# Identity products on TensorE ahead of its waits, in a hybrid encoder layer on eight cores

## Chip, cores, metric

The kernel runs on the 8 cores of one Trainium2 chip: two dies, cores 0 to 3 and 4 to 7. Each core has TensorE (PE; its weight loads are shown as PEld), VectorE (DVE), ScalarE (ACT), GpSimd (POOL) and a queue of transfers on SyncE (SP). The metric is the device time in microseconds of the slowest core.

## The reference

One layer on a sequence of 1024 tokens of width 1024:

```
x <- LN1(alpha*x + 1/2 * SwiGLU_a(x))
x <- LN2(alpha*x + W_out[ sig(G_dn) * P_dn(GatedDeltaNet(x)) + sig(G_pool) * P_pool(MultiScalePool(x)) ])
x <- LN3(alpha*x + CrossAttn(x, LN_mem(mem)))
x <- LN4(alpha*x + 1/2 * SwiGLU_b(x))
```

`mem` holds 256 tokens. SwiGLU has a hidden width of 2816. The delta net has 4 heads of 128 and is causal in chunks; the cross-attention has 4 heads of 256.

## The kernel before

The work is in tiles of 128 tokens. Every core runs all 8 tiles through the first SwiGLU, the first normalisation and the mixer's scan, with its input rotated so that the tile whose output it owns (`OWN`) is the last; a mask clears tiles that come later in the sequence. Everything behind the scan is done for the own tile alone.

Each engine has its own instruction stream, written out by hand in a block of its own, and semaphores join them; nothing reorders them. A `pe.wait_ge(...)` in the source becomes a wait of the next TensorE instruction. TensorE's stream has these stages:

1. **Memory.** `transposes("mem", ...)` turns the normalised memory MEMX (L616), ScalarE and VectorE split the result into high and low halves MTh and MTl, and 8 units (`unit`, `split_product`, L574 to L576) make keys and values. Each product of split operands is three matmuls. The input's transposes (L616 with X) stand between the units.
2. **First SwiGLU.** 11 pairs of 256 hidden columns (`PAIRS`): four units each, then `down`.
3. **First normalisation**, `down_and_norm`: for tile i the down product (two `down_tile` calls), which VectorE adds to X (L1578), and three tiles later (`LAG`) the turn of tile i-3. It works in PSUM banks 4 to 7 in turn; a product waits until VectorE has read the bank (`tile_read`). From i = 8 on `first_unit` brings in parts of the next projection, in bank 0 and 1.
4. **Projections and scan**, with parts of other products in between (`fill`, L811); the scan's products are `product` (L741) and its transposes `flip` (L736).
5. **Own tile.** The turn of ON once `o_gated` is there, which ScalarE copies to OT; the delta-net branch (L935); `turn` (L916) of MERGED; the mix product (L927); `turn` of the normalised X7 (`x2_t_ps`); queries (L950); scores (L960); `turn` of PROBS; attention (L969); the output product `xa_wo` in three passes (L983 to L985, `three_passes`); `turn` of X7 again (`x3_t_ps`); then the second SwiGLU (`gate_up`, `turn_hidden`, `down_block`). Between these VectorE does the normalisations (`residual_norm`; its last step, L1867, releases `norm_done`).

Weights of stage 5 come through a ring of buffers (`RING`); ScalarE and VectorE split each block into halves WHI and RING_R (L1320, L1882), at most two blocks ahead of TensorE's use.

`ident` is the 128x128 identity in fp32, the first part of MASK. It is loaded by the fifth transfer of SyncE, after both tiles of mem and the two vectors of its normalisation; the first TensorE instruction waits for it (`mask_in`). Both `ident` and X are fp32, not split; in the trace one call of `mm` on fp32 operands appears as two records, a transpose as one.

Of the kernel before, what the change touches and what calls it, by code (L numbers as in the profile page):

```python
# [19 lines left out]
P = 128  # L20
# [179 lines left out]
def build(nc, a):  # L200
    with ExitStack() as ctx:
# [158 lines left out]
        ident = MASK[:, M_ID, :]  # L360
# [207 lines left out]
        def _(pe):  # L568
            mm = nc.tensor.matmul

            def split_product(out, terms):

                for i, (lh, ll, rh, rl) in enumerate(terms):
                    mm(out, lh, rh, start=(i == 0), stop=False)  # L574
                    mm(out, lh, rl, start=False, stop=False)  # L575
                    last = mm(out, ll, rh, start=False, stop=(i == len(terms) - 1))  # L576
                return last
# [32 lines left out]
            def transposes(name, t, src):  # L610
                for g in range(2):
                    q = turned_tile(name, t, g)
                    pe.wait_ge(tile_read, q + 1)
                    for k in range(4):
                        c = 4 * g + k
                        last = nc.tensor.transpose(PS[:, 4 + q % 4, k * P:(k + 1) * P],  # L616
                                                   src[:, t, c * P:(c + 1) * P], ident)
                    last.then_inc(tile_ready, 1)
# [14 lines left out]
            def down_and_norm(m, ready):  # L633

                name = "ln1"
                pe.wait_ge(dw_lo, m + 2)
                lag = LAG[name]
                share = -(-48 // (lag + 1))
                for i in range(NT + lag):
                    if i < NT:  # L640
                        if i % 4 == 0:
                            ready(i // 4)
                        for n in range(2):
                            q = sum_tile(name, i, n)
                            pe.wait_ge(tile_read, q + 1)
                            down_tile(i, n, q)
                    else:
                        if i == NT:
                            slot_ready(S_QKV)
                            turned(name, 3)  # L650
                            pe.wait_ge(unit_read, U_QKV + 1)
                        first_unit((i - NT) * share, share)
                    if i >= lag:
                        pe.wait_ge(ln_done, LN_BASE[name] + i - lag + 1)
                        transposes(name, i - lag, X)
                first_unit(lag * share, 48 - lag * share)
                turned(name, NT - 1)


            pe.wait_ge(mask_in, 16)  # L660
            for t in range(MT):
                pe.wait_ge(ln_done, LN_BASE["mem"] + t + 1)
                transposes("mem", t, MEMX)
            turned("mem", MT - 1)
            for s in range(8):
                pe.wait_ge(kw_lo, s + 1)
# [232 lines left out]
            for n in range(NT - 2, NT):  # L899
                for stage in range(3):  # L900
                    scan_stage(n, stage)
                    fill_at(LAST_POINT + 3 * (n - OWN + 1) + stage)
            pe.wait_ge(sem("o_gated"), 1)
            flip(7, of(ON), "oT_ps")


            def block_arrived(b):
# [25 lines left out]
            for n in range(2):  # L933
# [2 lines left out]
                              start=(h == 0), stop=(h == HEADS - 1))  # L936
                last.then_inc(sem("dn_ready"), 1)
            flat = lambda t: t[:, :, :].rearrange("p k t -> p (k t)")
            turn(flat(MERGED), lambda i: pe.wait_ge(sem("merged"), i + 1), 2, "merged_t_ps")
            own_product(B_MIX, MT_, lambda i: pe.wait_ge(sem("merged_t"), i + 1), 4, "mix_ready")  # L940
            turn(X7, lambda i: pe.wait_ge(sem("norm_done"), i + 1), 2, "x2_t_ps")


# [12 lines left out]
            for n in range(2):  # L956
                pe.wait_ge(sem("q_t"), n + 1)
                for h in (2 * n, 2 * n + 1):
                    for c in range(2):
                        last = mm(PS[:, 4 + n, h % 2 * N_MEM:(h % 2 + 1) * N_MEM], QXT[:, 2 * h + c, :],  # L960
                                  mem_keys[:, 2 * h + c, :], start=(c == 0), stop=(c == 1))
                last.then_inc(sem("scores"), 1)
            turn(flat(PROBS), lambda i: pe.wait_ge(sem("probs"), i + 1), 2, "probs_t_ps")
            for n in range(2):
                pe.wait_ge(sem("probs_t"), n + 1)
# [21 lines left out]
            for n in range(2):  # L987
                for s in range(2):
                    if n == 0:
                        pe.wait_ge(sem("attended_lo"), s + 1)  # L990
                    hi, lo = split_half(n, s)
                    for k in range(4):
                        f = 4 * s + k
                        last = three_passes(PS[:, 4 + n, :], OXTh[:, f, :], OXTl[:, f, :], hi[:, k, :], lo[:, k, :],
                                            f == 0, f == KD - 1)
                    last.then_inc(sem("block_half"), 1)
            turn(X7, lambda i: pe.wait_ge(sem("norm_done"), 2 + i + 1), 2, "x3_t_ps")


# [971 lines left out]
```

## Time and profile before

| | |
|---|---|
| device time, three runs | 1351.95, 1376.09, 1480.74 us; median 1376.09 |
| profiled execution, span of the slowest core (core 2) | 1349.1 us; 2.85 below the lowest time (its own device time is not listed apart) |
| spans of the eight cores | 1332.8 to 1349.1 us |
| busy on core 2: PE, PEld, DVE, ACT, POOL | 1290.2, 1072.4, 502.4, 366.2, 363.3 us |
| PE records | 6494 |

The busy time is the union of an engine's instructions. PEclk in the windows is the granted share of TensorE's full clock: 1.00 is 2.4 GHz, 0.50 is 1.2 GHz. Before the first entry of its record, at 28.5 us on core 2, it prints 1.00 whatever the clock was; there the spacing of matmuls tells it.

### The profile page before, as it was taken

What the parts mean: (1) busy time and instruction counts of PE and PEld (TensorE: products, weight loads), DVE (VectorE), ACT (ScalarE), POOL (GpSimd) and SP (SyncE); (2) the same over time, 40 slices, a digit from 0 to 9 for tenths busy, and PEclk for the clock granted to TensorE, in tenths of its full rate; (3) what the DMA queues carried; (4) which work ended last, traced back from release to release, by engine and by line L of the source; (5) the groups of instructions that cost most, each with busy time, mean ns of one, the idle gap of its engine ahead of it and who ended that gap; (6) DMA issues with size and microseconds to landing.
All of it is one profiled execution on the core that took longest, in us unless ns stands there. A gap on an engine that the chain in (4) does not pass through costs nothing.

```text
span 1349.1 us, 15081 instructions; the slowest of 8 cores (1332.8 to 1349.1 us)
## 1 busy us (share of the span) xinstructions
PE 1290.2 (96%) x6494; PEld 1072.4 (79%) x6494; DVE 502.4 (37%) x768; ACT 366.2 (27%) x544; POOL 363.3 (27%) x208
## 2 busy tenths in 40 slices
PE   4998999999999999999999989999999999897997
PEld 4987888888888888888888867688898886386886
DVE  4511212122221213130303077356345343236998
ACT  2523020202111111111111124244433321044654
POOL 0024231313132322323232355213112101003453
PEclk9998999999999999999999989999999999877888
DMA  9752121213030303030312101121632122997990
GB/s 272 236 159 73 32 63 32 63 31 82 13 86 9 94 0 94 1 94 8 86 29 65 32 0 33 32 63 42 218 108 79 63 63 65 322 257 240 288 301 38
DMA packets 110850, 130.50 MB, mean 97 GB/s; under 512 B 4672, under 2 KB 88256, under 8 KB 110656
## 3 DMA queue, kind: packets, MB, share of 16 engines
q1 hardware_dynamic: 109120, 127.45, 32.9%
q10 hardware_dynamic: 1664, 2.10, 0.4%
q8 instruction: 51, 0.84, 0.3%
q14 instruction: 15, 0.12, 0.0%
HBM read 126.91 MB, written 2.62 MB: 96 GB/s over the span
## 4 chain that ended last, share of the span: by engine, by line
PE 88%; DVE 7%; DMA 2%; ACT 1%; SPq 1%; issue 1%; POOL 1%; DVEq 0%; ACTq 0%
PE PS L574 20%; PE PS L575 20%; PE PS L576 20%; PE PS L811 3%; PE PS L865 3%; PE PS L877 3%; PE PS L983 3%; PE PS L985 3%; PE PS L984 3%; PE PS L741 3%; PE PS L736 2%; PE PS L950 1%; PE PS L927 1%; DMA GUraw<-in_xa_wk 1%; DMA DWraw<-in_ffn_w_down 1%; DVE X L1550 1%
## 5 line engine op out<-in xcount | busy, mean ns | idle before, releaser
L574 PE MATMUL PS<-XTh,GUh 128*128 128x512 f32 x816 | 319.3, 391 | 4.4 <-DVE H L1639 3.4
L575 PE MATMUL PS<-XTl,GUh 128*128 128x512 f32 x816 | 318.5, 390 | 0.0
L576 PE MATMUL PS<-XTh,GUl 128*128 128x512 f32 x816 | 318.4, 390 | 0.0
L1639 DVE SCALAR_TENSOR_TENSOR H<-SIG,PS 128x512 f32<-128x512 f32 x44 | 30.3, 688 | 470.2 <-ACT SIG L1128 470.2
L574 PEld LDWEIGHTS PS<-XTh,GUh 128*128 128x128 f32 x816 | 153.9, 189 | 37.3 <-issue 5.0
L576 PEld LDWEIGHTS PS<-XTh,GUl 128*128 128x128 f32 x816 | 153.8, 188 | 32.2
L575 PEld LDWEIGHTS PS<-XTl,GUh 128*128 128x128 f32 x816 | 153.9, 189 | 31.8
L1363 POOL TENSOR_TENSOR GUl<-GUraw,GUh 128x2048 fp32r<-128x2048 f32 x26 | 119.6, 4600 | 121.4 <-ACT GUh L1052 121.4
L574 PE MATMUL PS<-DWh,HTh 128*128 128x512 f32 x352 | 139.2, 395 | 4.3 <-DVE X L1578 4.3
L1373 POOL TENSOR_TENSOR HTl<-H,HTh 128x512 fp32r<-128x512 f32 x44 | 56.8, 1291 | 316.4 <-ACT HTh L1130 316.4
L576 PE MATMUL PS<-DWh,HTl 128*128 128x512 f32 x352 | 138.6, 394 | 0.0
L575 PE MATMUL PS<-DWl,HTh 128*128 128x512 f32 x352 | 138.5, 393 | 0.0
L1593 DVE TENSOR_TENSOR X<-X,PS 128x512 f32<-128x512 f32 x144 | 99.0, 687 | 91.2 <-PE PS L576 90.8
L1128 ACT ACTIVATE SIG<-PS 128x512 f32<-128x512 f32 x44 | 26.3, 598 | 356.4 <-PE PS L576 356.4
L1882 DVE TENSOR_TENSOR RING_R<-RING,WHI 128x2048 fp32r<-128x2048 f32 (+1 forms) x37 | 98.7, 2714 | 11.4 <-ACT WHI L1320 11.4
L1368 POOL TENSOR_TENSOR DWl<-DWraw,DWh 128x2048 fp32r<-128x2048 f32 x11 | 50.4, 4584 | 162.8 <-ACT DWh L1057 162.8
L574 PEld LDWEIGHTS PS<-DWh,HTh 128*128 128x128 f32 x352 | 67.0, 190 | 19.3 <-DVE X L1578 4.3
L1512 POOL TENSOR_TENSOR RING_R<-RING,WHI 128x1024 fp32r<-128x1024 f32 x18 | 55.4, 3077 | 95.0 <-ACT WHI L1320 95.0
L576 PEld LDWEIGHTS PS<-DWh,HTl 128*128 128x128 f32 x352 | 67.0, 190 | 14.2
L575 PEld LDWEIGHTS PS<-DWl,HTh 128*128 128x128 f32 x352 | 67.1, 191 | 13.9
L1057 ACT ACTIVATE DWh<-DWraw 128x2048 fp32r<-128x2048 f32 x11 | 21.1, 1916 | 191.9 <-PE PS L576 180.3
L1320 ACT ACTIVATE WHI<-RING 128x2048 fp32r<-128x2048 f32 x37 | 69.0, 1913 | 6.5 <-PE PS L985 6.5
(262 smaller groups left out, 1760.8 us busy)
## 6 DMA issues: line engine op xcount, KB each, us to landing
RING<-in_w_in SPq DMA_DIRECT2D x6, 2048.0 KB, 14.3
GUraw<-in_ffn_w_gate SPq DMA_DIRECT2D x22, 512.0 KB, 4.0
GUraw<-in_ffn_w_up SPq DMA_DIRECT2D x22, 512.0 KB, 5.3
DWraw<-in_ffn_w_down SPq DMA_DIRECT2D x22, 512.0 KB, 8.0
RING<-in_ffn_w_gate SPq DMA_DIRECT2D x11, 1024.0 KB, 13.8
RING<-in_ffn_w_up SPq DMA_DIRECT2D x11, 1024.0 KB, 15.8
RING<-in_ffn_w_down SPq DMA_DIRECT2D x5, 2048.0 KB, 17.1
X<-in_x SPq DMA_DIRECT2D x4, 1024.0 KB, 15.0
```

Of the source, the lines that this page charges most:

```text
L574: mm(out, lh, rh, start=(i == 0), stop=False)
L575: mm(out, lh, rl, start=False, stop=False)
L576: last = mm(out, ll, rh, start=False, stop=(i == len(terms) - 1))
L741: last = mm(PS[:, bank, h * P:(h + 1) * P], lhsT(h), rhs(h), start=True, stop=True)
L811: last = mm(out, lhsT, rhs, start=start, stop=stop)
L1320: op(WHI[i % 2][s][:, 0:n], RING[BUF[b]][:, s * 2048:s * 2048 + n], ACT.Copy)\
L1363: tt(GUl[:, par, :, :], GUraw[:, :, :], GUh[:, par, :, :].bitcast(F32), ALU.subtract)\
L1368: tt(DWl[:, :, :], DWraw[:, :, :], DWh[:, :, :].bitcast(F32), ALU.subtract).then_inc(dw_lo, 1)
L1373: tt(HTl[to], H32[:, i % 2, :], HTh[to].bitcast(F32), ALU.subtract).then_inc(h_lo, 1)
L1512: tt(RING_R[buf][:, r], RING[buf][:, r], WHI[i % 2][1][:, n // 2:n].bitcast(F32), ALU.subtract)\
L1593: ins = v.tensor_tensor(x, x, PS[:, 4 + q % 4, :], ALU.add)
L1882: v.tensor_tensor(RING_R[buf][:, r], RING[buf][:, r], WHI[i % 2][s][:, 0:n].bitcast(F32), ALU.subtract).then_inc(sem("block_lo"), 1)
```

## The change

A helper `spin(bank, calls)` multiplies the identity by the identity, `calls` times, into the first 128 columns of a PSUM bank that nobody reads then. No semaphore is attached. It stands at ten places of TensorE's stream, ahead of a wait each time: 6 calls before the first turn of the memory and 14 after it; in the first normalisation 5, 4, 3, 2 and 1 calls before the down products of tiles 3 to 7; 10 before the turn of ON and 3 after it; 3 before the turn of MERGED, 14 before that of x2, 5 before that of PROBS and 22 before that of x3. That makes 92 calls. Nothing is removed, and no other engine's stream changes.

```diff
+            def spin(bank, calls):
+
+                for _ in range(calls):
+                    mm(PS[:, bank, 0:P], ident, ident, start=True, stop=True)
...
                     if i < NT:
                         if i % 4 == 0:
                             ready(i // 4)
+                        if i >= 3:
+                            spin(0, 8 - i)
                         for n in range(2):
                             q = sum_tile(name, i, n)
...
             pe.wait_ge(mask_in, 16)
+            spin(0, 6)
             for t in range(MT):
                 pe.wait_ge(ln_done, LN_BASE["mem"] + t + 1)
                 transposes("mem", t, MEMX)
+            spin(0, 14)
             turned("mem", MT - 1)
...
+            spin(2, 10)
             pe.wait_ge(sem("o_gated"), 1)
             flip(7, of(ON), "oT_ps")
+            spin(2, 3)
...
+            spin(6, 3)
             turn(flat(MERGED), lambda i: pe.wait_ge(sem("merged"), i + 1), 2, "merged_t_ps")
             own_product(B_MIX, MT_, lambda i: pe.wait_ge(sem("merged_t"), i + 1), 4, "mix_ready")
+            spin(6, 14)
             turn(X7, lambda i: pe.wait_ge(sem("norm_done"), i + 1), 2, "x2_t_ps")
...
+            spin(6, 5)
             turn(flat(PROBS), lambda i: pe.wait_ge(sem("probs"), i + 1), 2, "probs_t_ps")
...
+            spin(6, 22)
             turn(X7, lambda i: pe.wait_ge(sem("norm_done"), 2 + i + 1), 2, "x3_t_ps")
```

TensorE's stream at the start of the program, before the change; MASK is the identity, MEMX the memory, MTh its turned high half:

```order
1 L616 MATMUL PS<-MASK,MEMX 128x128 [waits tile_read,ln_done,mask_in]
2 L616 MATMUL PS<-MASK,MEMX 128x128 x3
3 L616 MATMUL PS<-MASK,MEMX 128x128 [waits tile_read]
4 L616 MATMUL PS<-MASK,MEMX 128x128 x3
5 L616 MATMUL PS<-MASK,MEMX 128x128 [waits tile_read,ln_done]
6 L616 MATMUL PS<-MASK,MEMX 128x128 x3
7 L616 MATMUL PS<-MASK,MEMX 128x128 [waits tile_read]
8 L616 MATMUL PS<-MASK,MEMX 128x128 x3
9 L574 MATMUL PS<-MTh,GUh 128x256 [waits unit_read,kw_lo,tile_read]
```

And with the change (the source lines below the new helper are five further down):

```order
1 L574 MATMUL PS<-MASK 128x128 [waits mask_in]
2 L574 MATMUL PS<-MASK 128x128 x5
3 L621 MATMUL PS<-MASK,MEMX 128x128 [waits tile_read,ln_done]
4 L621 MATMUL PS<-MASK,MEMX 128x128 x3
5 L621 MATMUL PS<-MASK,MEMX 128x128 [waits tile_read]
6 L621 MATMUL PS<-MASK,MEMX 128x128 x3
7 L621 MATMUL PS<-MASK,MEMX 128x128 [waits tile_read,ln_done]
8 L621 MATMUL PS<-MASK,MEMX 128x128 x3
9 L621 MATMUL PS<-MASK,MEMX 128x128 [waits tile_read]
10 L621 MATMUL PS<-MASK,MEMX 128x128 x3
11 L574 MATMUL PS<-MASK 128x128 x14
12 L579 MATMUL PS<-MTh,GUh 128x256 [waits unit_read,kw_lo,tile_read]
```

The six calls now carry the wait for the identity, and the first turn stands behind them; the 14 calls stand ahead of the first unit.

TensorE's stream around the turn of ON in the own tile, before:

```order
4598 L811 MATMUL PS<-RING_164,PFEAT 128x512 [waits block_in2,fill_read]
4599 L811 MATMUL PS<-RING_164,PFEAT 128x512 x3
4600 L736 MATMUL PS<-MASK,ON 128x128 [waits o_gated]
4601 L736 MATMUL PS<-MASK,ON 128x128 x3
4602 L935 MATMUL PS<-RING_165,OT 128x512 [waits block_in3,oT,fill_read]
4603 L935 MATMUL PS<-RING_165,OT 128x512 x7
```

And with the change:

```order
4607 L820 MATMUL PS<-RING_164,PFEAT 128x512 [waits block_in2,fill_read]
4608 L820 MATMUL PS<-RING_164,PFEAT 128x512 x3
4609 L574 MATMUL PS<-MASK 128x128 x10
4610 L745 MATMUL PS<-MASK,ON 128x128 [waits o_gated]
4611 L745 MATMUL PS<-MASK,ON 128x128 x3
4612 L574 MATMUL PS<-MASK 128x128 x3
4613 L946 MATMUL PS<-RING_165,OT 128x512 [waits block_in3,oT,fill_read]
4614 L946 MATMUL PS<-RING_165,OT 128x512 x7
4615 L574 MATMUL PS<-MASK 128x128 x3
```

Ten calls stand between the last products of the scan's fills and the wait for `o_gated`, three ahead of the wait for `oT`, and three behind the branch product, ahead of `merged`.

TensorE's stream from the output product to the second SwiGLU, before:

```order
4683 L985 MATMUL PS<-WHI_195,OXTl 128x512
4684 L916 MATMUL PS<-MASK,X 128x128 [waits norm_done]
4685 L916 MATMUL PS<-MASK,X 128x128 x3
4686 L916 MATMUL PS<-MASK,X 128x128 [waits norm_done]
4687 L916 MATMUL PS<-MASK,X 128x128 x3
4688 L983 MATMUL PS<-WHI_192,XT3h 128x512 [waits block_lo,x3_lo]
```

And with the change:

```order
4697 L999 MATMUL PS<-WHI_195,OXTl 128x512
4698 L574 MATMUL PS<-MASK 128x128 x22
4699 L927 MATMUL PS<-MASK,X 128x128 [waits norm_done]
4700 L927 MATMUL PS<-MASK,X 128x128 x3
4701 L927 MATMUL PS<-MASK,X 128x128 [waits norm_done]
4702 L927 MATMUL PS<-MASK,X 128x128 x3
4703 L997 MATMUL PS<-WHI_192,XT3h 128x512 [waits block_lo,x3_lo]
```

The 22 calls follow the last product of `xa_wo` directly, ahead of the first wait for `norm_done`.

## Rows read from the trace of the kernel before

**Rows 1.** The page's part 4: engines on the chain that ended last

```profile
PE 88%; DVE 7%; DMA 2%; ACT 1%; SPq 1%; issue 1%; POOL 1%; DVEq 0%; ACTq 0%
```

**Rows 2.** Cores: span, mean granted clock

```profile
core 2: 1349.1 us, clock 0.965
...
core 5: 1337.3 us, clock 0.985
```

**Rows 3.** TensorE's waits on core 2: total us, times, longest

```profile
PE PS L916 <- DVE X L1867: 10.6, 2, 6.6
...
PE PS L574 <- DVE X L1578: 4.3, 4, 2.1
...
PE PS L736 <- DVE ON L1835: 2.8, 1, 2.8
...
PE PS L916 <- DVE PROBS L1899: 2.0, 2, 1.6
PE PS L916 <- DVE MERGED L1845: 1.1, 1, 1.1
...
PE PS L935 <- issue: 0.8, 1, 0.8
```

**Rows 4.** Timeline of core 2, start and first normalisation: start, us, engine

```profile
2.59 0.51 SPq L449 DMA_DIRECT2D MASK<-in_masks  x1
...
13.27 3.65 PE L616 MATMUL PS<-MASK,MEMX 128*128 128x128 f32 x16 [13.27 <-DVE MEMX L1620]
...
16.77 1.91 ACT L1089 ACTIVATE GUh<-GUraw 128x2048 fp32r<-128x2048 f32 x1 [0.93 <-DMA GUraw<-in_xa_wk]
...
22.26 0.58 PE L574 MATMUL PS<-MTh,GUh 128*128 128x256 f32 x1 [5.34 <-DVE MTl L1562]
...
22.64 0.41 PE L575 MATMUL PS<-MTl,GUh 128*128 128x256 f32 x1
...
22.85 0.41 PE L576 MATMUL PS<-MTh,GUl 128*128 128x256 f32 x1
...
28.79 0.28 PE L575 MATMUL PS<-MTl,GUh 128*128 128x256 f32 x1
28.91 0.28 PE L576 MATMUL PS<-MTh,GUl 128*128 128x256 f32 x1
...
800.55 0.77 PE L574 MATMUL PS<-DWh,HTh 128*128 128x512 f32 x1 [0.87 <-DVE X L1578]
```

**Rows 5.** Transfers issued in 0 to 30, core 2; last column us to landing

```profile
MASK<-in_masks SPq DMA_DIRECT2D x1, 64.0 KB, 9.5
```

**Rows 6.** The chain, core 2, 1129 to 1160: start, us, what

```profile
1137.97 0.89 PE PS L741 x8
```

**Rows 7.** Windows, core 2: PE, PEld, DVE, ACT, POOL busy, PEclk, DMA share, GB/s

```profile
793.10:796.50 3.40, 3.40 (x10) 2.63 (x9) 3.33 (x7) 0.56 (x2) 1.82 (x2) 0.50 0.00 0
799.90:806.70 6.80, 6.15 (x17) 4.91 (x18) 6.18 (x12) 3.45 (x4) 5.63 (x4) 0.50 0.00 0
1148.00:1154.90 6.90, 6.08 (x11) 2.61 (x10) 0.00 (x0) 0.69 (x1) 0.00 (x0) 0.51 0.99 287
1182.20:1185.60 3.40, 3.40 (x17) 3.15 (x16) 0.20 (x1) 3.10 (x4) 0.00 (x0) 0.50 0.97 176
1186.00:1200.00 14.00, 14.00 (x107) 14.00 (x107) 7.20 (x3) 3.56 (x3) 2.67 (x1) 0.81 0.92 235
1230.00:1240.20 10.20, 7.31 (x21) 5.75 (x22) 7.66 (x6) 2.48 (x3) 1.73 (x1) 0.50 0.93 293
1240.30:1250.00 9.70, 9.70 (x40) 8.03 (x39) 4.67 (x3) 4.16 (x4) 2.41 (x1) 0.81 0.38 93
```

**Rows 8.** Timeline of core 5: memory turns; turn of x3

```profile
14.08 3.35 PE L616 MATMUL PS<-MASK,MEMX 128*128 128x128 f32 x16 [14.08 <-DVE MEMX L1620]
...
1225.24 1.11 PE L916 MATMUL PS<-MASK,X 128*128 128x128 f32 x4 [7.42 <-DVE X L1867]
```

**Rows 9.** Windows, core 5, columns as in rows 7

```profile
1260.00:1280.00 20.00, 18.32 (x81) 14.80 (x82) 19.59 (x13) 13.69 (x12) 8.37 (x3) 1.00 1.02 294
```

## Prediction

> **What bounds the kernel now.** I read the page first: its chain of work that ended last lies on TensorE for 88% of the 1349.1 us [rows 1]. A gap in TensorE's stream, or a slow stretch of it, is therefore on the path unless another engine sets the pace there. The cores come next: core 2 ends last at 1349.1 us with a mean granted clock of 0.965, while core 5 has 0.985 and ends at 1337.3 [rows 2]. TensorE's waits [rows 3] and the start [rows 4] show the places that the change touches: 5.34 us of idle ahead of the first memory projection; four waits for the residual add (L1578), the longest 2.1, in the first normalisation; 2.8 ahead of the turn of ON; 6.6 and, of the same 10.6, 4.0 ahead of the turns of X7; 1.6 ahead of PROBS; 1.1 ahead of MERGED. Together these are about 25 us.
>
> The reader should then look at what follows each wait. In the windows [rows 7] the granted clock is 0.50 or 0.51, which is the lower level of 1.2 GHz, from 793.1 to 796.5, 799.9 to 806.7, 1148.0 to 1154.9, 1182.2 to 1185.6 and 1230.0 to 1240.2. It is back at 0.81 from 1186 and from 1240.3. Each low stretch follows one of the waits, and TensorE is busy in nearly all of it, so it pays there. At the start the record names no level yet, but the timeline does by its spacing: the 256-column matmuls of the first projection start 0.21 us apart at 22.6 us and 0.12 apart at 28.8 [rows 4]. TensorE had stood idle before both.
>
> **The price of one added call.** The change adds 92 calls of identity by identity, fp32, 128 columns, none of which signals anybody. The trace of before has no such call, but its other fp32 products of 128 columns have the same shape: four calls of L741 appear as 8 records and take 0.89 us [rows 6], so a call costs 0.22 us at clock 1.00. At the low clock records of 128 columns run 3.65 us for 16, 0.21 each once the last one's tail is off [rows 4], so a call costs 0.43. At 0.81 it is 0.22/0.81, which is 0.27. All 92 would be 20.5 us at the full clock if nothing hid them. The lower bound of their price is zero, where the engine waits anyway.
>
> **Start: 6 calls, then 14.** The first six are released by the identity's arrival. Its transfer is issued at 2.59 us and takes 9.5 to land [rows 5], so they run from 12.1, cold, 6 x 0.43 = 2.6 us, until 14.7. The first turn of MEMX started at 13.27 [rows 4], so it slips by 1.4 us. What waits for it is ScalarE: it had finished with the turned tile at 15.84 and then stood idle 0.93 us for the transfer of GUraw, until it could start GUh at 16.77 [rows 4]. So 0.9 us of the slip is hidden and about 0.5 reaches the first projection (22.26 becomes 22.7). The transposes end near 18.1; the 14 calls follow, 3.1 us at the full clock and 6.0 at the low one. With TensorE active from 12.1 on, I take it that the clock is up before 22.7, since in the record it rose 6.2 us after the engine began at 22.26. What it gains: 6.2 us at 0.213 spacing become 3.5 at 0.12, which is -2.7. Sum: **-2.2 us**. From there to about 78 us TensorE never waits, so this arrives in full. Bounds: -2.7 if nothing slips, and +1.8 if the clock stays low (18.1 + 6.0 = 24.1 against 22.26).
>
> The row of core 5 shows that transposes alone can raise the clock: its 16 take 3.35 us instead of 3.65, after no other work on TensorE [rows 8]. The Trainium skill says in "TensorE: Matmul & The Clock Gate", Part 4: PE-mode transpose, that transpose mode does not count as busy for the clock. By that page the start could come out at +1.8, not -2.2, because the 14 calls would begin cold; the trace disagrees with it on core 5, so I keep the row's value.
>
> **First normalisation: 5, 4, 3, 2, 1 calls.** Five calls (1.1 us) go into the idle stretch of 2.1, four (0.9) into the 0.87 ahead of 800.55 [rows 4], and the last six calls (1.3) stand where the pace is VectorE's: in 799.9 to 806.7 VectorE is busy 6.18 of 6.8 us [rows 7]. So of the 9.6 us that TensorE runs at half clock here, only VectorE's missing 0.6 us was on the path: **-0.6**. Bounds: -1.2, and +1.3 if the last six calls are not covered.
>
> **Own tile.** Ten calls (2.2 us) stand in the 2.8 ahead of the turn of ON, three (0.7) in the 0.8 behind it, ahead of L935, while OT is copied [rows 3]. Both are covered. The low stretch 1148.0 to 1154.9 holds 6.08 us of TensorE work; at 1.00 it would take half: **-3.0**. Three calls (0.7) before MERGED lie in its 1.1 us. The turn's first half, which was not waiting, slips by 0.7, but its second half still starts when MERGED is complete: 0. Fourteen calls before the turn of x2 take 3.1 us at 1.00 and 3.8 at 0.81, in 4.0: covered by only 0.2 on core 2. The low stretch behind it holds 3.40 us at 0.50 that would run at 0.81: 3.40 x (1 - 0.50/0.81) = **-1.3**. Five before PROBS take 1.4 in 1.6, and core 2 has no low stretch there: 0. Twenty-two before the turn of x3 take 6.0 at 0.81 in 6.6, and the low stretch holds 7.31 us: 7.31 x 0.38 = **-2.8**. Cover gone, these places would cost 0.3 to 1 us each.
>
> **Sum.** -2.2 - 0.6 - 3.0 - 1.3 - 2.8 = -9.9 us. What is late next? In the last stage core 5, at clock 1.00, has VectorE at 19.59 and transfers at 1.02 of 1260 to 1280 [rows 9], while TensorE is at 18.32. VectorE starts that stage when TensorE frees its buffers, so it moves up along with TensorE; on core 2 TensorE is busy throughout at 0.81. I take one of the 9.9 us off for idle pieces that stay: on core 5 the last wait is 7.42 us [rows 8] and 22 calls at 1.00 fill only 4.9, leaving 2.5, about as much as the 2.8 that preceded a low stretch in the own tile. So -9: the span becomes 1340.1 us. The three times are 1351.95, 1376.09 and 1480.74 us; the profiled span stands 2.85 below the lowest and far from the median. Set against the lowest, the forecast is **1343 us**, 0.7% under it and 2.4% under the median. A measurement of this kernel can tell about 2% from no change.
>
> **Rival 1: the clock falls anyway.** The calls leave idle pieces of 0.2 to 2.5 us, and products of an identity may not hold the clock up. Then the covered calls cost nothing and gain nothing: 1350 to 1354 us. For it speaks only that no row shows this operand pair; against it, that even 16 transposes raised core 5's clock. Chance 0.12.
>
> **Rival 2, slower: the calls run at the low clock and outlast their waits.** At 0.43 a call the 14 ahead of the projection take 6.0 us (+1.8 with the slip), the ten before ON 4.3 in 2.8 (+1.5), the 14 before x2 6.0 in 4.0 (+2.0), the five before PROBS 2.2 in 1.6 (+0.6), the 22 before x3 9.5 in 6.6 (+2.9), and the first normalisation adds about 1.3. That is +10 us and no gain: 1362. It decides where the clock is already low as a wait begins; except at the start it is high there, so 0.05.
>
> **Rival 3: more of the run at 0.81.** Core 2 was at 0.81 in 1240.3 to 1250 and core 5 at 1.00 in 1260 to 1280 [rows 7, 9]. Every 100 us of dense TensorE work at 0.81 cost 23 us more, so the median run, 24 above the lowest, would be about 100 us more of it. Denser work could bring it on sooner: with the saving, 1376 - 9 = 1367, and more if it starts earlier still. For it speaks that two of three runs are long already; against, that the calls add 20 us to 1290. Chance 0.17. The Trainium skill ("TensorE: Matmul & The Clock Gate", Seeing it yourself) tells of a limiter that holds 13/16 of the clock once three cores of a die run dense matmuls, and that all-zero or all-ones operands don't trip it; the 0.81 of the trace agrees with that level.
>
> **Chances and range.** Forecast (1338 to 1349) 0.62, rival 1 0.12, rival 2 0.05, rival 3 0.17, and 0.04 that most of the 0.81 is absent and the time falls under 1325. The range 1336 to 1377 leaves out the far end of rival 3 and the last case. Against the lowest run nearly all of it is within 2%; faster by over 2% takes the last 0.04 and 0.11 for a comparison that holds a long run before; slower by over 2% takes half of rival 3.
>
> **What would show it.** In the profile after: identity products as 184 records of 0.11 us; the first MTh matmuls 0.12 apart from the start; windows behind the turns of ON, x2 and x3 at 1.00 or 0.81 and not 0.50; DVE still the releaser of each first turn. If identity records end as the wait's releaser, or a turn starts right behind them, the cover was too small. I am wrong if the 0.50 stretches stay, or if they go and the later stages' VectorE or transfers take the time back.

## The result: 0.57% faster, 7.7 us where the spans of the cores differ by 16 to 20

| | kernel before | changed kernel |
|---|---|---|
| median, us | 1364.57 (4 runs) | 1345.43 (4 runs) |
| all runs, us | 1351.95, 1353.05, 1376.09, 1480.74 | 1344.79, 1344.85, 1346.02, 1366.11 |
| profiled execution: span, us | 1349.1 | 1343.1 |
| spans of the eight cores, us | 1332.8 to 1349.1 | 1323.0 to 1343.1 |

The ratio is 0.9943 with an interval of 0.9928 to 0.9959, about 7.7 us of 1352.5; by the 2% bound it is no change. The ratio leaves out disturbed runs, in which cores of a die show a lower granted clock and end later: 1376.09 and 1480.74 us of the kernel before and 1366.11 us of the changed one. The forecast of 1343 lies 2.4 us under the median of the changed kernel, and the range held it; but it was also called 2.4% under the median of the kernel before, and of that the ratio shows a quarter. The changed kernel's profiled execution has a device time of 1344.85 us, 1.75 above its span. I had taken 2.85 for that difference, by setting the profiled span of before against the lowest of its times. A "low stretch" is from here on a stretch in which the granted clock is 0.50 while work runs.

The chain of the changed kernel and its cores come first, as for [rows 1] and [rows 2]:

```profile
PE 88%; DVE 7%; DMA 2%; ACT 1%; POOL 1%; issue 1%; SPq 1%; DVEq 0%; ACTq 0%
...
core 2: 1343.1 us, clock 0.971
...
core 5: 1339.4 us, clock 0.971
...
core 7: 1323.0 us, clock 0.996
```

TensorE still carries 88% of the chain, core 2 still ends last. Its span fell by 6.0 us where the sum said 9 to 9.9, and its clock rose from 0.965 to 0.971. Core 5, at clock 0.985 before, is now at 0.971 and ends 2.1 us later than it did: it ran at 0.81 from 1183 us on, and had not before. So a single execution of each says little about single cores.

TensorE's waits on core 2 of the changed kernel, which answer to [rows 3] (total us, times, longest):

```profile
PE PS L574 <- DMA MASK<-in_masks: 12.0, 1, 12.0
PE PS L621 <- POOL X L1403: 4.8, 3, 3.1
...
PE PS L927 <- DVE X L1882: 1.6, 2, 0.9
...
PE PS L745 <- DVE ON L1850: 0.6, 1, 0.6
PE PS L927 <- DVE MERGED L1860: 0.4, 1, 0.4
```

The waits for X7, 10.6 us in two, are 1.6 in two; that for ON, 2.8, is 0.6; that for MERGED 0.4. A wait did not vanish: TensorE reaches it later, and the releaser is still VectorE, so the calls were covered. L621 contains the first turn of the first normalisation, with 3.1 us of idle ahead of it and no call there.

Windows of core 2 of the changed kernel, columns as in [rows 7]. They lie at the first normalisation, the scan's begin (two), the branch product behind the turn of ON, the turn of x2, the stage behind, the turn of x3, and the last stage:

```profile
795.90:799.30 3.40, 3.29 (x16) 3.29 (x17) 3.39 (x6) 1.55 (x2) 3.21 (x3) 0.50 0.02 5
...
935.50:938.30 2.80, 0.76 (x6) 0.49 (x6) 2.73 (x7) 2.32 (x5) 2.08 (x5) 1.00 0.83 238
939.30:949.50 10.20, 10.20 (x49) 10.20 (x49) 5.16 (x17) 2.55 (x4) 1.27 (x1) 0.50 1.02 332
...
1150.70:1158.20 7.50, 7.50 (x22) 3.67 (x23) 1.78 (x3) 0.00 (x0) 0.00 (x0) 1.00 0.90 263
1178.00:1184.70 6.70, 6.58 (x58) 6.13 (x57) 2.48 (x2) 4.91 (x4) 0.31 (x1) 1.00 1.03 335
1185.00:1220.00 35.00, 34.32 (x194) 31.07 (x194) 17.29 (x15) 16.26 (x20) 9.33 (x3) 0.81 1.01 293
1228.70:1236.00 7.30, 7.30 (x28) 6.11 (x29) 4.20 (x4) 1.86 (x3) 0.00 (x0) 0.81 1.01 290
1300.00:1330.00 30.00, 30.00 (x121) 24.89 (x120) 27.32 (x18) 19.24 (x18) 12.06 (x4) 0.81 0.29 104
```

Against [rows 7], the stretch behind ON went from 0.51 to 1.00, the one behind x2 from 0.50 to 1.00, the one behind x3 from 0.50 to 0.81. In the normalisation one of the two low stretches is left. And one at 0.50 stands where core 2 had none before: 939.3 to 949.5, at the begin of the scan.

Where core 2's 6.0 us came from, by the first TensorE record of each stage:

| stage begins with | before | after | moved by |
|---|---|---|---|
| turn of MEMX | 13.27 | 14.77 | +1.5 |
| first projection, MTh | 22.26 | 22.69 | +0.4 |
| first SwiGLU | 79.23 | 76.94 | -2.3 |
| first turn of the first normalisation | 798.59 | 796.01 | -2.6 |
| end of that normalisation's products | 846.89 | 843.62 | -3.3 |
| first product with ST in the scan | 989.31 | 990.76 | **+1.5** |
| turn of ON | 1147.72 | 1149.18 | +1.5 |
| product with MERGED_T | 1161.22 | 1159.77 | -1.5 |
| products behind the turn of x2 | 1182.82 | 1179.15 | -3.7 |
| turn of x3 | 1232.33 | 1226.54 | -5.8 |
| second SwiGLU's down product | 1256.36 | 1248.15 | -8.2 |
| end | 1349.10 | 1343.07 | -6.0 |

Behind the start, two stages take longer than before. The scan's first part takes 78.5 us and not 73.8, which is the low stretch of the windows. The last stage takes 2.2 more; in it 0.81 held to 1338.7, and before it ended at 1325.6.

### The profile page after: what moved, and what is told of

Read it like the earlier page. It is cut to its first block, busy times and chain, and to the rows that moved or that the text cites. A ratio compares the mean times of both kernels' runs of the same rounds, so it can differ in the third digit from the quotient of the medians.

```text
span 1343.1 us, 15448 instructions; the slowest of 8 cores (1323.0 to 1343.1 us)
## 1 busy us (share of the span) xinstructions
PE 1302.8 (97%) x6678; PEld 1091.8 (81%) x6678; DVE 504.3 (38%) x768; ACT 366.1 (27%) x544; POOL 363.1 (27%) x208
## 4 chain that ended last, share of the span: by engine, by line
PE 88%; DVE 7%; DMA 2%; ACT 1%; POOL 1%; issue 1%; SPq 1%; DVEq 0%; ACTq 0%
PE PS L579 20%; PE PS L580 20%; PE PS L581 20%; PE PS L820 3%; PE PS L874 3%; PE PS L886 3%; PE PS L750 3%; PE PS L997 3%; PE PS L998 3%; PE PS L999 3%; PE PS L745 2%; PE PS L963 1%; PE PS L938 1%; DMA DWraw<-in_ffn_w_down 1%; DVE X L1565 1%; PE PS L621 1%
```

## Experiments

Each is the changed kernel with the edit shown. A time is the median of all runs: 4 of the changed kernel, 10 of a_again, 9 of e_scan, 12 or 13 of the three e_more_places kernels, and one of each other kernel. In brackets stands the kernel before in the same measurement: 1364.57 is a median of 4 runs, 1344.41 of 18, 1344.88 of 29, and 1343.71 and 1351.77 are one run each. A single run tells nothing of a difference of a few us; such kernels are read by their profiles. "Low" counts the cores of eight that show a low stretch at that place in the profiled execution. "Own part" is from the turn of ON to the second SwiGLU, on cores at clock 1.00.

| kernel | time, us (before) | own part | low behind ON, x2 | low behind x3 | low at the scan |
|---|---|---|---|---|---|
| before | 1364.57 | 79.2 to 81.4 | 8 | 8 | 1 |
| changed | 1345.43 (1364.57) | 75.3 to 75.7 | 0 | 4 | 4 |
| b_again | 1344.38 (1344.41) | 79.2 to 81.6 | 8 | 8 | 2 |
| a_again | 1340.38 (1344.41) | 75.3 to 75.8 | 0 | 6 | 4 |
| e_scan | 1341.51 (1344.41) | 75.3 to 75.4 | 0 | 7 | **0** |
| e_start_only | 1351.09 (1344.41) | 80.0 to 81.7 | 8 | 8 | 1 |
| e_own_only | 1339.04 (1343.71) | 75.3 to 75.8 | 0 | 7 | 1 |
| e_no_first_six | 1338.60 (1343.71) | 75.4 to 75.8 | 0 | 7 | 3 |
| e_transposes | 1339.54 (1343.71) | 75.3 to 75.8 | 0 | 6 | 2 |
| e_double | 1347.39 (1343.71) | 80.5 to 80.6 | 0 | 0 | 3 |
| e_no_norm | 1343.25 (1351.77) | 75.4 to 75.8 | 0 | 5 | 1 |
| e_more_places | 1342.94 (1344.88) | 75.3 to 75.9 | 0 | 6 | **0** |
| e_more_places_x3 | 1335.52 (1344.88) | 75.4 | 0 | 5 | **0** |
| e_more_places_ffn | 1337.14 (1344.88) | 75.4 to 75.8 | 0 | 8 | **0** |

**b_again** and **a_again** are the kernel before and the changed kernel unedited. They ask how far one execution speaks for the kernel.

> The kernel before, once more, for a second profile. The profiled kernel with the change shows a low stretch (granted clock 0.50) of 10.2 us at the start of the scan on four cores (1, 2, 5, 6), where before had it on core 0 alone; it costs core 2 4.7 us. Theory A: the low stretch comes by the moment at which the stage starts and not by the change, so this run has it on another set of cores, anywhere from 1 to 5. Theory B: the change brings it on, so here it is on at most one core. Both expect the five other low stretches (first projection, first normalisation, behind ON, x2 and x3) on all or nearly all of the eight cores.

> The kernel with the change, once more, timed. The first measurement gave a ratio of 0.9943. Theory A expects 0.993 to 0.996, with the low stretch at the start of the scan again on some cores, not the same ones; theory B expects it on at least four. Both expect no low stretch behind ON and x2 on any core, none at the first projection on cores where the turns start late, and one of 3.4 us in the first normalisation on every core, since TensorE waits up to 3.1 us for the first normalised tile there, where no calls stand.

The window of the scan's begin in b_again, core 2, columns as above:

```profile
943.50:953.70 10.20, 10.20 (x50) 10.20 (x50) 5.19 (x17) 2.56 (x4) 1.27 (x1) 0.50 0.97 266
```

It is the stretch that core 2 of the changed kernel showed, 10.2 us at 0.50 with TensorE busy throughout, in the kernel before; it stands on cores 0 and 2. So it does not take the change to bring it on. The ratio of a_again is 0.9946 (0.9908 to 0.9984), the gain of the first measurement again. By the medians of all runs, 1340.38 and 1344.41, it is only 4.0 us or 0.3%, which the interval holds too. The kernel before mostly takes 1342 to 1346 us there, so the three times given at first (median 1376.09) are no measure of it.

**e_scan** puts calls ahead of the two waits of the scan's first products.

```diff
                         pe.wait_ge(sem("inverse_t"), lev_count(p - 1, LEVELS - 1, t))
+                    if p == 0:
+                        for _ in range((5, 2)[t]):
+                            mm(PS[:, 4, 0:P], ident, ident, start=True, stop=True)
                     pe.wait_ge(sem("inv0"), m + 1)
```

> The change, and in addition five identity calls ahead of the first wait for inv0 of the scan's first pair and two ahead of the second (idle 1.4 and 0.7 us before). Theory A and B: the low stretch at the start of the scan is gone on all cores, the calls (1.1 and 0.45 us) are hidden, and the part from the turn of KVF to the first product with ST takes 73.8 us on every core and not 78.5 on some. The span of a core that had it falls by 4.7 us; the time of the slowest core by 0 to 5, ratio to before 0.990 to 0.994. A rival, that the stage's many 64-column matmuls hold the clock down whatever stands ahead, expects the low stretch to stay on 2 to 5 cores.

TensorE at the scan's begin (start us, us, engine, line, in brackets the idle before and its releaser), first core 2 of the changed kernel, then core 3 of e_scan:

```profile
936.90 0.66 PE L745 MATMUL PS<-MASK,T 128*128 128x128 f32 x4 [1.37 <-DVE T L1785]
938.23 0.66 PE L745 MATMUL PS<-MASK,T 128*128 128x128 f32 x4 [0.67 <-DVE T L1785]
```

```profile
941.46 1.28 PE L861 MATMUL PS<-MASK 128*128 128x128 f32 x10
943.00 0.66 PE L745 MATMUL PS<-MASK,T 128*128 128x128 f32 x4 [0.26 <-DVE T L1788]
943.49 0.61 PE L861 MATMUL PS<-MASK 128*128 128x128 f32 x4
944.33 0.66 PE L745 MATMUL PS<-MASK,T 128*128 128x128 f32 x4 [0.23 <-DVE T L1788]
```

The waits of 1.37 and 0.67 us are 0.26 and 0.23, and no core has the stretch; all eight take 73.8 us for the part that takes 78.5 with it. The ratio is 0.9958 (0.9927 to 0.9990), over the 0.990 to 0.994 expected, and cannot be told from that of a_again. Only those executions can gain whose slowest core would have had the stretch. The single runs hint at more than the ratios do: the lowest of the ten of a_again is 1336.72 us, and four of the nine of e_scan lie below it.

**e_start_only** keeps only the 6 and 14 calls of the start, **e_own_only** only the calls of the own tile.

```diff
-                        if i >= 3:
-                            spin(0, 8 - i)
...
-            spin(2, 10)
             pe.wait_ge(sem("o_gated"), 1)
...
-            spin(6, 22)
             turn(X7, lambda i: pe.wait_ge(sem("norm_done"), 2 + i + 1), 2, "x3_t_ps")
```

And e_own_only, which leaves out the others:

```diff
-                        if i >= 3:
-                            spin(0, 8 - i)
...
-            spin(0, 6)
             for t in range(MT):
...
-            spin(0, 14)
             turned("mem", MT - 1)
```

> Only the 6 and the 14 calls at the start; the other 72 are left out. Theory A: the first turn of MEMX is late by about 1.4 us on core 2, the first projection by 0.4, and the start of the first SwiGLU is 2.3 us earlier than before (from 79.2 to about 77); the low stretches behind ON, x2 and x3 and in the first normalisation are back at their length on all cores. If instead the start's gain is handed back in the first SwiGLU (a transfer that comes no earlier), the first normalisation starts as late as before.

> Only the 57 calls in the own tile; the start's 20 and the first normalisation's 15 are left out. Theory A: from the turn of ON to the first product of the second SwiGLU 75.3 us on a core at clock 1.00 and 79.5 on one at 0.81, as with the whole change (79.2 to 81.6 and about 87 in the kernel before); the part from the first projection to the first SwiGLU is 55.5 to 57 us again. If the own tile's gain depended on the earlier parts, it would stay above 79.

Two windows behind the turns of ON and x2, core 2 of e_own_only; and behind ON, core 2 of e_start_only:

```profile
1146.00:1154.00 8.00, 7.84 (x26) 4.10 (x27) 1.39 (x2) 0.69 (x1) 0.00 (x0) 1.00 1.03 332
1174.00:1184.00 10.00, 9.44 (x81) 9.00 (x82) 6.63 (x4) 6.74 (x6) 2.66 (x1) 1.00 0.94 303
```

```profile
1147.30:1154.10 6.80, 5.98 (x10) 2.54 (x10) 0.00 (x0) 0.69 (x1) 0.00 (x0) 0.50 1.04 307
1164.90:1181.50 16.60, 12.55 (x28) 5.31 (x27) 5.86 (x10) 0.03 (x1) 0.99 (x1) 0.81 0.98 321
```

The own tile's calls alone bring its part to 75.3 to 75.8 on every core and the mean of the eight spans from 1338.8 (b_again; 1340.7 in the first profile of before) to 1331.3; the whole change has 1335.0 and 1332.3 in its two profiles. The start's calls alone leave 1340.4. In that kernel cores 2 and 3 ran at 0.81 from 1165 us on, as in the kernel before, and end 5 us behind the next core, so its time is no loss by the calls. The start missed its expectation: core 2 begins the first SwiGLU at 79.44 us and not at about 77, and the mean of the eight cores is 78.3 against 78.6 before. So the gain in these profiles comes from the own tile.

**e_no_first_six** leaves out the six calls ahead of the first turn of MEMX.

```diff
             pe.wait_ge(mask_in, 16)
-            spin(0, 6)
             for t in range(MT):
```

> The change without the 6 calls ahead of the first turn of MEMX. They delayed that turn by up to 1.5 us and the first projection by 0.4 to 0.8. If only their delay counts, the first projection starts 0.4 to 0.8 us earlier here and the first SwiGLU too. If they are what raises the clock in time, the 14 calls behind the turns run partly at the low level, end after the projection could start, and the first SwiGLU starts 1 us or more later than with the change. I expect the second on about half of the cores, since transposes and calls run 3.7 and up to 6 us from 13.3 on and the clock rises somewhere in them: between 1 us later and 0.8 earlier.

TensorE at the start, core 2 of the changed kernel (it answers to [rows 4]), then core 0 of e_no_first_six, then a window of core 0 of the changed kernel:

```profile
12.04 2.93 PE L574 MATMUL PS<-MASK 128*128 128x128 f32 x12 [12.04 <-DMA MASK<-in_masks]
14.77 3.35 PE L621 MATMUL PS<-MASK,MEMX 128*128 128x128 f32 x16
17.95 3.29 PE L574 MATMUL PS<-MASK 128*128 128x128 f32 x28
22.69 0.39 PE L579 MATMUL PS<-MTh,GUh 128*128 128x256 f32 x1 [1.45 <-DVE MTl L1577]
22.92 0.28 PE L580 MATMUL PS<-MTl,GUh 128*128 128x256 f32 x1
```

```profile
14.82 3.65 PE L621 MATMUL PS<-MASK,MEMX 128*128 128x128 f32 x16 [14.82 <-DVE MEMX L1634]
18.26 3.47 PE L574 MATMUL PS<-MASK 128*128 128x128 f32 x28
22.77 0.39 PE L579 MATMUL PS<-MTh,GUh 128*128 128x256 f32 x1 [1.05 <-DVE MTl L1576]
23.00 0.28 PE L580 MATMUL PS<-MTl,GUh 128*128 128x256 f32 x1
23.11 0.28 PE L581 MATMUL PS<-MTh,GUl 128*128 128x256 f32 x1
```

```profile
22.10:25.50 3.40, 3.40 (x19) 3.40 (x18) 1.78 (x1) 0.00 (x0) 0.00 (x0) 0.50 0.95 320
```

Turns without the six calls take 3.65 us for 16 records and not 3.35, so the six do raise the clock early. But the products behind are 0.12 apart in both, so on these two cores the 14 calls suffice. Over the eight cores the turn starts at 14.3 us on average and not 15.2, a low stretch in the start remains on 1 core against 3 (changed) and 6 (a_again), and the first SwiGLU begins at 76.75 on average: changed 77.57, a_again 78.76, before 78.57. By these averages the six calls cost 0.8 to 2.0 us of what the 14 give, where the expectation had them useful on half of the cores.

The window shows what core 2 does not: on core 0 the clock falls again as the first projection begins, behind the 2.01 us of idle that the 14 calls leave there. In the six profiles with just these 6 and 14 calls at the start (changed, a_again, e_scan, e_start_only, e_transposes, e_no_norm) such a low stretch stands on 29 of 48 cores. The part from the first projection to the first SwiGLU takes 54.2 us without it, 55.7 with one of 3.4 us, and 55.5 to 57.0 in the kernels without these calls.

**e_transposes** makes each call of two transposes of the identity instead of one product.

```diff
                 for _ in range(calls):
-                    mm(PS[:, bank, 0:P], ident, ident, start=True, stop=True)
+                    for _ in range(2):
+                        nc.tensor.transpose(PS[:, bank, 0:P], ident, ident)
```

> Each call is replaced by two transposes of the identity, which take as long (0.11 us each) at the same places. If transposes hold the clock up as well as products, nothing changes: no low stretch behind ON and x2, 75.3 us from the turn of ON to the second SwiGLU at clock 1.00, first projection at the full clock. If the Trainium skill's rule holds ("TensorE: Matmul & The Clock Gate", Part 4: PE-mode transpose: they do not count as busy), the low stretches behind ON, x2 and x3 are back at 3.4 to 10.2 us and that part takes 79 us or more. Core 5 of the kernel before speaks for the first.

TensorE around the turn of ON, core 2 of the changed kernel, then core 1 of e_transposes with the window behind it:

```profile
1146.20 2.39 PE L574 MATMUL PS<-MASK 128*128 128x128 f32 x20
1149.18 0.66 PE L745 MATMUL PS<-MASK,ON 128*128 128x128 f32 x4 [0.59 <-DVE ON L1850]
1149.67 0.83 PE L574 MATMUL PS<-MASK 128*128 128x128 f32 x6
1150.66 1.53 PE L946 MATMUL PS<-RING,OT 128*128 128x512 f32 x3 [0.15 <-issue]
```

```profile
1143.66 2.35 PE L575 MATMUL PS<-MASK 128*128 128x128 f32 x20
1146.66 0.66 PE L746 MATMUL PS<-MASK,ON 128*128 128x128 f32 x4 [0.65 <-DVE ON L1851]
...
1146.00:1160.00 14.00, 12.76 (x48) 7.00 (x48) 3.37 (x5) 1.88 (x3) 0.00 (x0) 1.00 1.00 345
```

The two read alike: 20 records in 2.35 us, 0.65 of idle, and clock 1.00 behind them, on all eight cores. Transposes hold the clock up as products do. The Trainium skill's page "TensorE: Matmul & The Clock Gate", Part 4: PE-mode transpose, says that transposes don't count as TensorE being busy in the way products do. This run disagrees with it: behind the turns of ON and x2 the clock is 1.00 on 8 of 8 cores.

**e_double** issues twice the calls, 184.

```diff
-                for _ in range(calls):
+                for _ in range(2 * calls):
```

> Twice as many calls at each of the ten places, 184. This puts a price on cover that is gone. Theory A, by the idle left over in the kernel with the change: the turn of MEMX 1.3 us later; the first projection 2 to 3 us later; from the turn of ON to the second SwiGLU +0.5 (behind ON), +0.3 (MERGED), +2.2 (x2), +0.6 (PROBS) and +2.4 (x3) at clock 1.00, so 81 and not 75.3; ahead of ON +1.7; the first normalisation +1. In all 8 to 11 us on the slowest core, less 1.7 to 3.4 where the low stretch ahead of the second SwiGLU goes. A rival, that an added call costs nothing since it is merged into waits whatever its number, expects no change at all.

Around the turns of ON and x3, core 0 of e_double; then the turn of x3 on core 2 of the changed kernel:

```profile
1146.29 4.63 PE L574 MATMUL PS<-MASK 128*128 128x128 f32 x40
1150.76 0.60 PE L745 MATMUL PS<-MASK,ON 128*128 128x128 f32 x4
...
1219.50 9.98 PE L574 MATMUL PS<-MASK 128*128 128x128 f32 x88
1229.32 1.04 PE L927 MATMUL PS<-MASK,X 128*128 128x128 f32 x8
```

```profile
1219.80 6.05 PE L574 MATMUL PS<-MASK 128*128 128x128 f32 x44
1226.54 1.41 PE L927 MATMUL PS<-MASK,X 128*128 128x128 f32 x8 [0.69 <-DVE X L1882]
1228.70 0.55 PE L997 MATMUL PS<-WHI,XT3h 128*128 128x512 f32 x1 [0.75 <-DVE XT3l L1927]
```

No idle time stands behind the calls in e_double: they end the waits themselves, which is how too small a cover shows. It costs 5.2 us in the own part (80.5 against 75.3; 81 expected), 2.5 to 3 at the first projection (25.7 us on average against 22.8 and 23.3), and 0.5 in the normalisation (48.1 against 47.6; 1 expected). It also ends the low stretch behind x3 on all cores, which gives the last stage back 1.5 us (107.5 against 109). The mean of the eight spans is 1340.3, 5.3 and 8.0 above the two profiles of the changed kernel; the one run came to 1347.39 against 1343.71. It confirms 0.11 us a record, with nothing hidden: 88 records took 9.98.

**e_no_norm** leaves out the fifteen calls of the first normalisation.

```diff
-                        if i >= 3:
-                            spin(0, 8 - i)
```

> The change without its 15 calls in the first normalisation. So far the low stretch at the start of the scan stood on 5 of 32 cores in the four profiles of kernels without these calls and on 16 of 40 in the five with them and without calls at the scan. Theory A says the calls there gain 0.7 us only where a second low stretch would have stood, and that the moment at which the scan starts decides about its low stretch: then it should be on 0 to 2 cores here if the calls in the normalisation are what moves that moment, and on 3 or 4 if the start's or nothing in particular does. The normalisation takes 47.6 us on cores with one low stretch of 3.4 us, as with the change, and 48.3 on those with two.

That stage takes 47.6 us on seven cores and 48.3 on the eighth. In b_again, without any calls, it takes 47.6 on all eight; in the kernel before 48.3 on two, core 2 among them. In the five profiles without calls there it takes 48.3 on 3 of 40 cores, each time where the second low stretch lasts 6.8 us. So the kernel before mostly has the 47.6 too, and the calls are not shown to buy core 2's 0.7 us. The low stretch at the scan stood on 1 core. Counting that stretch over all kernels without calls at the scan: 6 of 40 cores have it where the normalisation has no calls (before, b_again, e_start_only, e_own_only, e_no_norm), and 16 of 40 where it has them (changed, a_again, e_no_first_six, e_transposes, e_double). The calls may make it likelier. Eight cores of one execution are not independent samples, so this is a tally and no proof.

**e_more_places**, **e_more_places_x3** and **e_more_places_ffn** look for a better version. The first is e_scan with 20 calls for 14 at the start and 12 ahead of the first turn of the first normalisation; the second adds five before x3; the third adds ten to the first instead, inside the first SwiGLU. The diff shows the edits beside that of e_scan, the last two pieces being those of the second and the third kernel.

```diff
                     if i >= lag:
+                        if i == lag:
+                            spin(0, 12)
...
-            spin(0, 14)
+            spin(0, 20)
...
-            spin(6, 22)
+            spin(6, 27)
...
+                        if j == 0 and i == 2:
+                            spin(4, 10)
                         unit(U_FFN1 + 4 * j + i, i % 2, [(feature_terms(c, m, half(h)), HALF) for m in range(2)])
```

> The change with calls at more of its idle pieces: 7 at the start of the scan as in the run e_scan, 12 ahead of the first turn of the first normalisation (idle 3.1 us in the change, and the low stretch that all eight cores kept there), and 20 in place of 14 ahead of the first projection (idle 1.2 to 2.1). Theory A: no low stretch at the first projection, in the first normalisation and at the scan; per core 0 to 1.5 us, about 0.7 and 0 to 4.7 us less than with the change. The slowest core falls to 1331 to 1335 us, ratio to before 0.990 to 0.993. If the normalisation's pace is VectorE's, the low stretch there was worth nothing and the gain is at its lower end.

> As e_more_places, with 27 in place of 22 calls ahead of the turn of x3. At clock 1.00 they take 6.0 of the 7.4 us of idle there, and at 0.81 7.4, which is 0.8 more than the 6.6 there. Theory A: the low stretch of 3.4 to 6.8 us ahead of the second SwiGLU goes on cores at 1.00, the last stage takes 107 us and not 109 (as on the cores of the change that lacked it), ratio 0.0010 to 0.0015 below that of e_more_places where no core runs at 0.81; where some do, no gain and up to 0.8 us lost.

> As e_more_places, with 10 more calls (2.2 us) ahead of the third unit of the first SwiGLU, where TensorE waits 0.2 to 7.2 us for weights and the clock then runs low for 3.4 to 6.8 us on most cores. Since what is waited for is a transfer, ten calls leave up to 5 us of idle on the slow cores: theory A expects the low stretch to get shorter or go on cores that waited under 4 us (1.6 us each), to stay on the others, and up to 2 us lost on a core that waited 0.2. On the slowest core that is 0 to -1.6 us against e_more_places.

Windows of core 3 of e_more_places: the first projection, the first SwiGLU's begin, the first turn of the normalisation, the scan's begin. Then the slowest core of e_more_places, and that of e_more_places_x3:

```profile
23.00:29.00 6.00, 6.00 (x53) 6.00 (x52) 0.36 (x1) 1.73 (x1) 0.00 (x0) 1.00 1.00 297
76.00:106.00 30.00, 26.23 (x106) 21.27 (x105) 1.38 (x2) 9.74 (x9) 12.05 (x5) 0.91 0.59 182
790.00:800.00 10.00, 9.55 (x62) 8.41 (x61) 9.86 (x19) 3.65 (x5) 7.73 (x4) 1.00 0.01 2
939.00:950.00 11.00, 10.96 (x93) 10.18 (x93) 6.53 (x20) 4.77 (x10) 2.55 (x2) 1.00 1.00 302
...
core 4: 1331.6 us, clock 0.995
```

```profile
core 1: 1335.6 us, clock 0.987
```

The start, the normalisation and the scan are at 1.00 on all cores, and the eight spans lie between 1327.8 and 1331.6; the slowest is 8.3 us under that of a_again. The timed ratios are 0.9949 (0.9910 to 0.9988), 0.9938 (0.9907 to 0.9969) and 0.9935 (0.9902 to 0.9969). All three are faster than the kernel before, by less than the 0.990 to 0.993 expected of the first, and by the ratios none can be told from the change at 0.9943. Of the 37 runs of the three, 19 lie below the lowest of the ten of a_again, 1336.72, so a small further gain is possible, but not shown. In the normalisation the low stretch was worth nothing: the stage takes 47.6 us without it as with it. Twenty calls ahead of the first projection leave no low stretch there on any of the 24 cores. Five more calls before x3 missed their aim: with 1.4 us of idle left, a low stretch stayed on 5 cores against 6, and the last stage takes 108 us or more and not 107. Ten calls inside the first SwiGLU took the low stretch at its begin (100 to 108 us) from 8 cores to 4. In e_more_places_x3 cores 0 and 1 went to 0.81 from 1278 us on. What a removed low stretch gives is of the size of what such episodes and the first SwiGLU's own spread (713 to 723 us over the cores of all profiles) take.

## Why the prediction was right where it was, and wrong where it was

**What bounds the kernel: right.** TensorE holds 88% of the chain in both, and where the own tile's low stretches went, the end moved.

**Price of a call: right.** 0.22 us at clock 1.00: 20 records in 2.39 us, 28 in 3.29, 44 in 6.05 at 0.81. The 6 cold ones took 2.93 us for 2.6 in the sum.

**Start: right on core 2 (-2.3 for -2.2), not for the kernel.** The slip was 1.5 (1.4 predicted), the projection started at 22.69 (22.7 predicted), its products were 0.12 apart. Averaged over eight cores the gain is 1.0 us in the changed kernel and none in a_again, and a kernel without the six calls has 1.8. What failed is the step that the clock, once up, would stay up: the calls end 1.2 to 3.3 us before the projection, and on 3 and 6 of the eight cores it fell again behind that idle. That core 2 was not among them is luck. The rival price of +1.8 fell on core 2: the clock was up before the first projection.

**First normalisation: -0.7 for -0.6, but not by the calls.** The number is luck: b_again has the shorter stage on all cores without a call. Of the two low stretches of [rows 7] in this stage one of 3.4 us is left, 795.9 to 799.3; it stands behind 3.1 us of idle ahead of the first turn, where the change has no call, and all eight cores have it. With 12 calls there, in the three last kernels, it is gone, and the stage takes as long. That bears out the prediction's reading that the low clock costs little here.

**Own tile: the mechanism is right and carries the result; the term of x3 is right on core 2 alone.** ON and OT -2.9 for -3.0, the branch product at 1.00 for 0.50. The stretch to the turn of x2 gave -2.1, which the sum did not have: on core 2 the 0.81 began at 1184.8 and not at 1165.5. The x2 part gave -2.2 for -1.3 for the same reason, PROBS 0 for 0, x3 -2.4 for -2.8.

On cores at 1.00 in both kernels, which the 0.81 does not blur, ON and OT give 1.4 to 2.9 us, the stretch to the turn of x2 nothing (17.9 us in both), and the x2 part 2.0 to 2.7. From the turn of x3 to the down product the four cores of the changed kernel take 21.0 us on average, against 21.3 on the six of the kernel before: the term of x3 is 0.3 us there. The piece of idle left behind the 22 calls was foreseen, and it decides here: on the four cores at 1.00, 2.5 us of 7.4 are left, and with that comes a low stretch of 3.4 to 6.8 us that was 10.2 before. On core 2 0.69 us was left and no low stretch came; but three cores of e_no_norm have one behind the same 0.7 us.

**The step that failed is the reference of the forecast.** The sum gave 9 us, and 1343 was set against the lowest of three times, 0.7% under it. The same sentence put it 2.4%, or 33 us, under their median of 1376.09. Of these 33 us 24 are the distance from the median to the lowest run. No term of the sum stands for them, since no call removes what makes such runs long. The runs showed 7.7 us (0.57%) in place of the 33, against the 1351.95 and 1353.05 of the kernel before. Its further runs, 18 and 29, have medians of 1344.41 and 1344.88. With 1.8 us between span and device time, as in every later profile, the forecast would have been 1341.9.

**In the sum, a term is missing and the last stage was put at nothing.** The sum came to -9.9 and took one off; core 2 lost 6.0. The missing term is the begin of the scan, which I had left as it was: +4.7 us on core 2, behind waits of 1.37 and 0.67 us. e_scan shows it: calls in those waits remove the stretch from all eight cores. The other is the last stage at +2.2, where 0.81 ended 13 us later; why it did is open. Without these two core 2 would have gained 12.9 us, 3 over my 9.9, most of it the own tile at 1.00 where the sum had 0.81. So on core 2 this surplus made up for nearly half of what the two terms cost, and 6.0 lies as near to 9 as it does partly by luck.

**Rival 1 (the clock falls anyway): fell** behind ON and x2, where no core of any kernel with those calls has a low stretch. It holds in part at the start, and for x3, where on the cores at 1.00 the calls end 2.5 us early. **Rival 2 (calls outlast the waits at the low clock): fell** for the change. e_double outlasts them at the high clock. **Rival 3 (more at 0.81): open.** Four cores had 0.81 in the profiled execution against four before, but in a_again none had it. Of the kernels that were run several times, 16 of 60 runs with the calls and 12 of 51 without took over 1360 us, which does not support it.

## What to carry to other kernels

Look behind each wait of TensorE, not only at it. Where the granted clock halves behind a wait of one to a few microseconds, as here, unneeded products in the wait can hold it up. They cost 0.22 us each here at clock 1.00, and nothing while they stay within the wait. They pay where TensorE's work behind the wait is on the path, as in the own tile; in the first normalisation the last low stretch went and nothing was gained. Fill to just short of the releaser's time on the core with the most to wait, and read it from the idle left behind the calls. Before pricing such a change by one core of one execution, read all eight: here their spans differed by 16 us before and 20 after, over twice the whole gain. Set a forecast against a time that the kernel mostly takes, and not against a median of three.

## What the runs showed of the hardware that I had not expected

- Transposes of the identity hold the clock up as products do (e_transposes, clock 1.00 behind 20 of them), though nearly all the identity's values are zero. So do the products of the identity by itself.
- A wait as short as 1.37 us followed by one of 0.67 can be followed by 10.2 us at clock 0.50 with TensorE busy all the while, on some cores and not on others with the same stream (4 of 8 in the changed kernel); filling it to 0.26 and 0.23 ended that on all. All low stretches lasted 3.4, 6.8 or 10.2 us.
- The 0.81 can come on part of a die alone and late: at 1165 us on cores 2 and 3 (before, e_start_only), at 1268 on cores 0 and 1 (before), at 1181 to 1185 on four and six cores where the own tile's calls are in (changed, e_no_norm), at 1278 on cores 0 and 1 (e_more_places_x3), and in most profiles on no core. What sets the level off was not tried, and stays open.
